# Expert FFN on one core: one weight unit sent in uneven pieces, the final norm vector in six

### What does this kernel compute?

```python
D_MODEL, SEQ, N_META, N_EXPERTS, TOP_K, D_FF = 1024, 256, 16, 32, 4, 1024

def swiglu_clamped(hh):
    x_glu = jnp.minimum(hh[..., ::2], SWIGLU_LIMIT)
    x_lin = jnp.clip(hh[..., 1::2], -SWIGLU_LIMIT, SWIGLU_LIMIT)
    return x_glu * jax.nn.sigmoid(SWIGLU_ALPHA * x_glu) * (x_lin + 1.0)

# moe_ffn: for each group of tokens of an expert e
    def body(acc, inp):
        tok, wt, e = inp
        hb = swiglu_clamped(u[tok] @ w1[e] + b1[e])      # w1[e]: (1024, 2048)
        yb = (hb @ w2[e] + b2[e]) * wt[:, None]          # w2[e]: (1024, 1024)
        return acc.at[tok].add(yb), None

# reference, after the mixing sub-layer
        h = h + moe_ffn(u, ...)
    h = rms_norm(h, norm_final_g)
    return h[:, N_META:]
```

### What was edited?

The two halves of unit 9 are no longer sent as one 128-row transfer each. Of each half, three transfers take the rows 0, 4, 8, ..., the rows 1, 5, 9, ... and the rows 2, 6, 10, ... (32 rows each); the remaining 32 rows go in eight transfers of four rows, the four rows 32 partitions apart. TensorE waits for a new semaphore as well when it comes to unit 9. The broadcast of `norm_final_g` is cut into transfers of 112, 8, 4, 2, 1 and 1 rows.

```diff
-        LAST_UNITS = UNITS - 4
+        LAST_UNITS, UNEVEN_UNIT, UNEVEN = UNITS - 4, 2 * PLACES - 1, 4
...
+        GFIN_ROWS = (112, 8, 4, 2, 1, 1)
...
+            def uneven_part(u, part):
+
+                dst, src = part_buf(u, part), unit_source(u)[:, BUF * part:BUF * part + BUF]
+                for c in range(3):
+                    sp.dma_start(dst[c::4, :], src[c::4, :]).then_inc(uneven_loaded if c else place_loaded[u % PLACES], 16)
+                for j in range(32 // UNEVEN):
+                    r = slice(4 * j + 3, P, P // UNEVEN)
+                    sp.dma_start(dst[r, :], src[r, :]).then_inc(uneven_loaded, 16)
...
                 for u in range(PLACES, 2 * PLACES):
                     for part in range(2):
                         sp.wait_ge(slot_used, 2 * (u - PLACES) + part + 1)
-                        fetch_part(u, part, place_loaded[u % PLACES])
+                        if u == UNEVEN_UNIT:
+                            uneven_part(u, part)
+                        else:
+                            fetch_part(u, part, place_loaded[u % PLACES])
...
-            sp.dma_start(gfin, bass.AP(g_fin.tensor, 0, [[0, P], [1, D]])).then_inc(gfin_in, 16)
+            r0 = 0
+            for n in GFIN_ROWS:
+                sp.dma_start(gfin[r0:r0 + n, :], bass.AP(g_fin.tensor, 0, [[0, n], [1, D]])).then_inc(gfin_in, 16)
+                r0 += n
...
-            dve.wait_ge(gfin_in, 16)
+            dve.wait_ge(gfin_in, 16 * len(GFIN_ROWS))
...
             def unit_arrived(u, rounds=0):
 
                 pe.wait_ge(place_loaded[u % PLACES], rounds * 16 * 3 + 16 * (u // PLACES) + 16)
+                if u == UNEVEN_UNIT:
+                    pe.wait_ge(uneven_loaded, 2 * 16 * (2 + 32 // UNEVEN))
```

### Where does the old version spend its time?

One profiled execution on the slowest core, in us unless ns is written; L12 is line 12 of the kernel. 1 busy time (PEld: TensorE's weight loads), 2 busy tenths in 40 slices (PEclk: granted clock), 3 DMA queues, 4 the chain that ended last, 5 costly groups with the idle time before them and its releaser, 6 DMA issues.

```text
span 1381.3 us, 18188 instructions
## 1 busy us (share of the span) xinstructions
PE 1312.8 (95%) x7377; PEld 661.8 (48%) x7377; DVE 379.9 (28%) x946; ACT 282.9 (20%) x638; POOL 24.2 (2%) x40
## 2 busy tenths in 40 slices
PE   9999999999999999999999899989989999999996
PEld 5677787556885543433343333333333333333332
DVE  2156476676121611211121112111112211112112
ACT  3136334473001211111111111111111111111111
POOL 3000000000000000000000000000000000000000
PEclk9999999999999999999999999999999999999999
DMA  8843443445957799999999999999999999999994
GB/s 286 242 123 118 153 129 123 121 126 181 315 180 304 278 410 433 425 437 426 433 429 433 426 435 427 429 434 424 439 425 434 429 430 430 428 433 431 432 422 178
DMA packets 62399, 469.28 MB, mean 340 GB/s; under 512 B 3589, under 2 KB 36633, under 8 KB 48076
## 3 DMA queue, kind: packets, MB, share of 16 engines
q1 hardware_dynamic: 58780, 457.63, 81.3%
q0 software_dynamic: 1952, 5.61, 1.4%
q10 hardware_dynamic: 1584, 4.78, 1.0%
HBM read 466.61 MB, written 1.13 MB: 339 GB/s over the span
## 4 chain that ended last, share of the span: by engine, by line
PE 59%; DMA 36%; DVE 3%; issue 1%; ACT 1%; SPq 0%; POOL 0%; DVEq 0%
PE bank L1368 57%; DMA arena<-in_w 30%; DMA ring<-in_w 6%; PE bank L1832 0%; PE bank L1488 0%; DVE arena L1272 0%; PE bank L1780 0%; DVE arena L1270 0%; DVE arena L1269 0%; DVE arena L1268 0%; ACT arena L657 0%; PE bank L1675 0%; PE bank L1490 0%; DVE arena L998 0%; DVE ring L1034 0%
## 5 line engine op out<-in xcount | busy, mean ns | idle before, releaser
L1368 PE MATMUL bank<-ring,arena 128*64 128x512 f32 (+1 forms) x2024 | 499.3, 602 | 24.3 <-DMA ring<-in_w 23.5
L1368 PE MATMUL bank<-arena 128*128 128x64 bf16 (+6 forms) x3162 | 405.4, 383 | 27.4 <-DMA arena<-in_w 16.3
L1368 PEld LDWEIGHTS bank<-ring,arena 128*64 128x64 f32 (+1 forms) x2024 | 174.9, 143 | 304.4 <-issue 294.5
L1368 PEld LDWEIGHTS bank<-arena 128*128 128x128 bf16 (+3 forms) x3162 | 175.9, 122 | 260.1 <-issue 235.9
L1368 PE MATMUL bank<-arena,ring 128*128 128x256 f32 (+4 forms) x1408 | 283.3, 379 | 1.6 <-ACT ring L679 1.5
L1368 PEld LDWEIGHTS bank<-arena,ring 128*128 128x128 f32 (+1 forms) x1408 | 229.8, 180 | 47.2 <-issue 4.8
L1268 DVE TENSOR_SCALAR arena<-bank 128x256 f32<-128x256 f32 x64 | 27.1, 423 | 724.1 <-PE bank L1368 724.1
L852 ACT ACTIVATE arena<-arena 128x256 f32<-128x256 f32 x64 | 26.7, 417 | 519.7 <-DVE arena L1268 519.7
L1368 PE MATMUL bank<-arena,wdt 64*128 64x512 f32 (+1 forms) x280 | 69.4, 602 | 2.0 <-issue 2.0
L861 ACT ACTIVATE arena<-bank 128x512 f32<-128x512 f32 x32 | 19.1, 597 | 215.3 <-PE bank L1368 215.3
L1368 PEld LDWEIGHTS bank<-arena,wdt 64*128 64x128 f32 (+1 forms) x280 | 24.5, 181 | 46.3 <-issue 44.7
(11 more groups left out here) (252 smaller groups left out, 575.1 us busy)
## 6 DMA issues: line engine op xcount, KB each, us to landing
ring<-in_w SPq DMA_DIRECT2D x48, 4096.0 KB, 40.3
arena<-in_w SPq DMA_DIRECT2D x34, 4096.0 KB, 40.4
ring<-in_w SPq DMA_DIRECT2D x18, 2048.0 KB, 16.0
ring<-in_w_in SPq DMA_DIRECT2D x34, 1024.0 KB, 5.8
arena<-in_w SPq DMA_DIRECT2D x9, 2048.0 KB, 9.6
ring<-in_w_ssm SPq DMA_DIRECT2D x8, 1024.0 KB, 8.4
ring<-in_w_att SPq DMA_DIRECT2D x16, 256.0 KB, 7.0
ring<-in_w_out SPq DMA_DIRECT2D x4, 1024.0 KB, 4.9
```

The source lines that it names most:

```text
L1368: return tn.matmul(o, lhsT, rhs, start=first, stop=last, skip_group_check=True)
```

### How fast was the old version?

| what | value |
|---|---|
| median of 3 runs | 1381.0 us (1380.38 to 1381.68) |
| profiled execution | 1383.1 us, span 1381.3 us |
| TensorE busy | 1312.8 us (95%) |
| queue of SyncE's transfers | 457.63 MB, 81.3% of 16 engines |
| chain that ended last, by engine | PE 59%, DMA 36%, DVE 3% |
| mean granted TensorE clock | 0.986 |

### What was expected?

From about 734 us weight transfers bound the kernel, eight late DMA engines setting the end; relieving these by 2.4 us lands weights some 2.1 us earlier, giving 1379.0 us, 8 times in 10 between 1376.8 and 1386.5.

### What happened to the run time?

The edit cost 0.56% of the run time.

The kernel became slower: 1389.75 us median (1387.55 to 1392.1, 5 runs) against 1381.68 us (1380.38 to 1382.82, 5 runs), a ratio of 1.0056 (95% interval 1.0046 to 1.0067). The prediction was 1379.0 us, with an upper bound of 1386.5 us. The profiled execution of the kernel after took 1392.1 us, the slowest of the five, with a span of 1390.2 us; the one before took 1383.1 us, with a span of 1381.3 us.

The account below looks back on a forecast made before the run.

Parts of the forecast that it names:

- TensorE's tail follows the late engines' transfers: End of kernel: weights land some 2.1 us earlier and TensorE's tail moves with them, to about 1379 us.
- every row goes at 0.60 us, whichever transfer and engine bring it: Unit 9: an engine moves 27.3 GB/s, a 16 KB row in 0.60 us; twelve engines relieved 2.4 us, four get 7.2 us more.
- The gain of 2.4 us on the late engines: Unit 9, both halves: twelve engines carry four rows less, so the late ones end at 1360.4 us instead of 1362.8 us.
- a four-row transfer uses four engines, always the same, and that they are among the early ones: Unit 9: the same four engines get twelve rows more, 7.2 us; if early, they end at 1360.7 us.
- The prediction's named way to the slower side: The four engines contain late ones, which end 7.2 us later: 1388 us; slower in all had chance 0.27.
- TensorE has slack at unit 9: At unit 9 TensorE has slack, since it waits for no weights before 734 us.
- the norm vector is off the path: End of kernel: the norm vector's transfer runs out before 1370 us, its first reader starts at 1372.91 us.
- more and smaller transfers are free to issue: SyncE's queue: twenty more small issues cost nothing that the chain shows.

### Why was the prediction wrong?

**The main cause.** The four-row transfers, whose rows are 32 partitions apart, slowed all the traffic beside them. From 512 to 536 us, while unit 9 was under way, 16 KB rows took 1104 ns at the median instead of 611 ns and 32 KB rows 1732 ns instead of 1213 ns. Between 500 and 540 us 3.96 MB less were moved than before (13.26 against 17.22 MB), 9.2 us of the full 430 GB/s. That it is a matter of which rows go together is shown by two kernels that loaded 32 rows of a late unit in eight four-row transfers, left out 96 others (1.5 MB), and differed only in the rows taken: within partitions 0 to 15 and 32 to 47, rows kept their 614 and 1215 ns and the kernel took 1375.81 us; 32 partitions apart, rows took 1261 and 2479 ns and the kernel took 1381.66 us. The likely reason, inferred and not shown, is that the first set are the partitions that the four engines write anyway, while in the second a row is brought by another engine than the one that usually writes its partitions.

**That TensorE's tail follows the late engines' transfers: right.** The prediction had the end of the kernel move with the engines that finish last. At its end the kernel before waits for them, and a delay of the transfers at unit 9, 850 us ahead of the end, came out there whole: 9.2 us lost, less the 2.4 us by which most engines were relieved, is 6.8 us, and the first matmuls of the last unit started 7.0 us later (1368.12 against 1361.14 us). It holds for a relief as well: in the kernel with the four-row transfers within partitions 0 to 15 and 32 to 47, twelve engines had 4.9 us less to carry, and it was 5.4 us faster than the kernel before (1375.81 against 1381.23 us by medians).

**That every row goes at 0.60 us, whichever transfer and engine bring it: this step failed.** The prediction's sum counted rows per engine (twelve engines four rows less, four engines twelve rows more) and priced each at 0.60 us, a rate that rows of the kernel before show only for 128-row transfers. The gain of 2.4 us on the late engines was booked on it. In its place the runs showed a price for all traffic during the four-row transfers: 9.2 us of lost rate, more than the gain of 2.4 us that the sum had booked. Had the prediction asked which partitions each engine writes, it would have had the rival by which moving load between engines has a price of its own: the Trainium skill ("DMA: Bandwidth & Descriptors", section "The descriptor swizzle") says that in a 128-partition load each engine writes one port of SBUF. If so, a row moved to another engine still has to pass the port of its partitions, on which another engine is at work. The two kernels with the rows of the four-row transfers chosen differently (614 against 1261 ns for a 16 KB row) fit this statement of the Trainium skill; no row here numbers engines or ports.

**That a four-row transfer uses four engines, always the same, and that they are among the early ones: borne out by the tail.** Afterwards twelve engines' worth of traffic (328 GB/s) lasted to the end and four ended early, where it had been eight and eight. The prediction's named way to the slower side, four late engines 7.2 us behind at 1388 us, comes close to the measured time, but by luck, as it is not what happened: it has no place for 3.96 MB lost in one window or for rows that take up to twice as long.

**That TensorE has slack at unit 9: right, and it did not help.** The chain of work that ended last passed from TensorE to the transfers at 583 us instead of 734 us. Slack in TensorE hides a late unit, but not lost rate: each later unit queued behind the same bytes.

**That the norm vector is off the path: wrong.** Its six pieces alone made the kernel 1384.01 us against 1381.55 us, ratio 1.0016 (1.0006 to 1.0026). Its reader did have time to spare. But the early engines send their part of the pieces while the late ones still bring the last weights; for about 3 us the weights' rows took 1178 ns instead of 612 ns. That the 112 rows of the largest piece fall on the engines otherwise than 128 do is an inference from this slowing. In that kernel's profile the first matmuls of the last unit start 0.63 us later than before, and the last scatter took 2.81 us instead of 2.05 us.

**That more and smaller transfers are free to issue: right.** Each half of unit 9 sent in four 32-row transfers, each with rows four partitions apart, left the time at 1381.86 us against 1381.55 us. In the kernel after, the unit behind unit 9 was issued at 514.60 us against 515.00 us before, so the many issues held nothing up.

The parts together: 32-row transfers about 0, norm vector some 2.5 us by medians (0.8 to 3.6 us by the interval), so that most of the 8.1 us is left for the four-row transfers. They were not run alone in exactly the change's form.

### What carries over to other kernels?

Before you shift load between DMA engines by cutting a transfer into few rows, test whether the chosen rows slow the traffic beside them: here they taxed all of it, and with other rows of the same size they did not. Measure by the duration of a single row, since the engines looked fully busy (8 and 9 tenths) while rows took nearly twice as long. Pieces that are harmless alone (663 ns a row) or that nobody waits for (the norm vector) still cost time if transfers that set the end are running beside them.

### What did the runs show that was not expected?

- All engines slow down, not only the four that carry the four-row transfers. In a kernel that sent 64 rows of unit 9 in sixteen such transfers and left out 64 others, nine tenths of the other engines' 32 KB rows took over 2136 ns from 516 to 526 us, instead of 1213 ns. Why so few rows halve the whole traffic stays open. The slow set also differs from the harmless one in the distance of its four rows from each other, in SBUF and in HBM (32 apart against four apart); no run separates this wholly from the question of which engine brings a row. Against it stand rows of 663 ns for the slow set alone, and the norm vector, whose pieces slowed other rows without reading anything new. It is open as well why 32-row transfers with rows four apart did not slow anything, as no row shows which engines bring them.
- The DMA engines of the kernel before are not level: from 1353.5 us to 1362.8 us only half of the traffic goes on (about 218 of 437 GB/s). What puts half of the engines 9.3 us behind is not known.
- The last scatter differs between executions. In the profile of after the eight last matmul records took 3.46 us, at a mean granted clock of 0.72 of 2.4 GHz from 1376 to 1382 us, so partly at 1.2 GHz, after TensorE had been idle for 2.48 us; before it was 2.05 us at 1.00. With the wait ahead of it this makes 1.9 us of the 8.9 us between the two profiles. The kernel with eight four-row transfers 32 partitions apart, whose norm vector went whole, showed 2.67 us at 0.86, so it does not hang on the pieces of the norm vector alone.
